# Order of the gate preparation on VectorE and ScalarE in a hybrid retention / HGRN2 step

### What does this kernel compute?

```python
q = silu(hq) * HG_DK ** -0.5                       # 8 heads of 128
f = lb + (1 - lb) * sigmoid(hf)                    # gate, one forward, one backward
# recurrence, forward and backward:  S_t = diag(f_t) S_{t-1} + k_t v_t^T,  o_t = S_t^T q_t
# with k = 1 - f, and b = cumsum(log f) inside a chunk:
a = einsum('bthk,bshk,btshk->bhts', q, k, exp(b_t - b_s))       # inside the chunk
o = einsum('bhts,bshv->bthv', a, v) + einsum('bthk,bhkv->bthv', q * exp(b), S)
S = exp(b_last) * S + einsum('bshk,bshv->bhkv', k * exp(b_last - b), v)
o_hg = head_rms(of + ob) * hg_norm_w * silu(hog)                # o_ret likewise with silu(rg)
merged = sigmoid(gr) * y_ret + sigmoid(gh) * y_hg
```

### Which lines change?

It touches the order of instructions on VectorE and ScalarE. No instruction's operation or shape changes, except that one table load of ScalarE is dropped.

- VectorE, preparation: the low parts are placed elsewhere. At slabs `hi` 0, `hog` 7 and `gh` 0 the loop's own split is skipped. Instead one stands after the key sum (for half 1 that is slab 120; for half 0 there is nothing left to do there), one after the decays' arguments (slab 89 or 121), one after the level-0 multiply (90 or 122). Before, slabs 89 and 120, 121 were split ahead of the clamp, 90 or 122 after the scans, 91 or 123 after the level arguments.
- VectorE: the level-0 arguments stand ahead of the decays' arguments, and the level-0 multiply moves from the end of unit 0 into the preparation, ahead of the decays' multiplies.
- ScalarE: the level-0 exponentials stand ahead of the four decay exponentials, behind the high part of slab n + 6 (90 or 122).
- ScalarE, gates: silu table and silu of `hog` at slab 128 (`rq` 1), silu of `rg` at slab 129 (`rk` 3); the load of the logarithm's table behind them is dropped (the output's own table loads at slab 131 stay).

```diff
@@ hg_prep_act
             act.preload_act_table_set(LOG_EXP_TABLE)
             split_act(act, n + LEAD + 1)
+            hg_level_act(act, f, 0)
             act.wait_ge(hg_pre, 2 * f + 2)
@@ hg_prep_dve
             dve.tensor_tensor(k_sum[:], flat(key[:, 0]), flat(key[:, 1]), ALU.add).then_inc(hg_ksum, 1)
+            split_dve(dve, n + LEAD - 1)
             dve.wait_ge(hg_ln, 2 * f + 1)
...
-            split_dve(dve, n + LEAD + 1)
             dve.wait_ge(hg_ln, 2 * f + 2)
...
             dve.tensor_tensor(key[:, 1], p_b[:, :, 0:P], key[:, 1], ALU.add).then_inc(hg_keyl, 1)
+            hg_arguments(dve, f, 0)
             if f:
                 mix_ready(dve, "hk0")
                 mix_ready(dve, "ho0")
-            dve.wait_ge(hg_keyl, 2 * f + 2)
...
-            hg_arguments(dve, f, 0)
-            split_dve(dve, n + LEAD + 2)
+            split_dve(dve, n + LEAD)
             mix_read(dve, "qT")
+            hg_level_dve(dve, f, 0)
+            split_dve(dve, n + LEAD + 1)
             dve.wait_ge(hg_decexp, f + 1)
...
+        def hg_level_dve(dve, f, u):
+            dve.wait_ge(hg_exp, LEVELS * f + u + 1)
+            dve.tensor_tensor(q_lev[:, u % 2, :], q_lev[:, u % 2, :], q_half(f), ALU.mult).then_inc(hg_qk, 1)
@@ hg_unit_dve
-            if v < LEVELS:
-                dve.wait_ge(hg_exp, LEVELS * f + v + 1)
-                dve.tensor_tensor(q_lev[:, v % 2, :], q_lev[:, v % 2, :], q_half(f), ALU.mult).then_inc(hg_qk, 1)
+            if 0 < v < LEVELS:
+                hg_level_dve(dve, f, v)
@@ hg_step_act
                     hg_prep_act(act, f, N[key_])
-                    hg_level_act(act, f, 0)
@@ ScalarE, loop over the mixer's slabs
                 hg_step_act(act, key_)
+                if key_ == ("rq", 1):
+                    act.preload_act_table_set(SILU_TABLE)
+                    gates_act(act, ACT.Silu, (("hog", silu_hog),))
                 if key_ == ("rk", 3):
-                    act.preload_act_table_set(SILU_TABLE)
-                    gates_act(act, ACT.Silu, (("hog", silu_hog), ("rg", silu_rg)))
-                    act.preload_act_table_set(LOG_EXP_TABLE)
+                    gates_act(act, ACT.Silu, (("rg", silu_rg),))
@@ VectorE, loop over the mixer's slabs
-                split_dve(dve, n + LEAD)
+                if (name, i) not in (("hi", 0), ("hog", 7), ("gh", 0)):
+                    split_dve(dve, n + LEAD)
```

### What does the profiler show before the change?

One profiled execution on the slowest core, in us unless ns is written; L12 is line 12 of the kernel. 1 busy time (PEld: TensorE's weight loads), 2 busy tenths in 40 slices (PEclk: granted clock), 3 DMA queues, 4 the chain that ended last, 5 costly groups with the idle time before them and its releaser, 6 DMA issues.

```text
span 917.3 us, 10598 instructions; the slowest of 8 cores (911.3 to 917.3 us)
## 1 busy us (share of the span) xinstructions
PE 848.3 (92%) x4009; PEld 704.8 (77%) x4009; DVE 622.1 (68%) x911; ACT 343.5 (37%) x471; POOL 83.5 (9%) x78
## 2 busy tenths in 40 slices
PE   4899999999999999996898999977989998979995
PEld 2788888888888888894886889866878886668884
DVE  3849766756566655468587555768649828979995
ACT  3231111001110001125645554455636447567882
POOL 0214221111211111220000000000000000000000
PEclk9599999999999999999899999997989999989999
DMA  8869855555555563231743344454426389979990
GB/s 247 256 189 321 277 184 184 185 182 193 207 199 181 186 234 108 95 112 46 260 145 107 100 139 177 161 160 140 138 76 217 115 263 343 292 262 323 339 309 23
DMA packets 49635, 176.04 MB, mean 192 GB/s; under 512 B 6288, under 2 KB 6576, under 8 KB 49456
## 3 DMA queue, kind: packets, MB, share of 16 engines
q1 hardware_dynamic: 48144, 170.77, 55.9%
q10 hardware_dynamic: 1440, 4.59, 1.3%
HBM read 172.70 MB, written 2.64 MB: 191 GB/s over the span
## 4 chain that ended last, share of the span: by engine, by line
PE 81%; DVE 10%; ACT 4%; issue 3%; DMA 2%; SPq 0%; POOL 0%; DVEq 0%; ACTq 0%; POOLq 0%
PE acc L443 45%; PE acc L475 8%; PE acc L491 8%; PE mix L1426 3%; PE acc L427 3%; DVE w_lo L371 3%; PE mix L475 3%; PE mix L565 1%; PE mix L1008 1%; ACT w_hi L359 1%; DMA c_col<-c_col_dram 1%; PE mix L499 1%; PE acc L456 1%; DMA raw<-w_dram 1%; PE mix L1024 1%
## 5 line engine op out<-in xcount | busy, mean ns | idle before, releaser
L371 DVE TENSOR_TENSOR w_lo<-raw,w_hi 128x1024 fp32r<-128x1024 f32 x183 | 221.3, 1224 | 90.6 <-ACT w_hi L359 57.9
L443 PE MATMUL acc<-h_hi,w_hi 128*128 128x512 f32 (+1 forms) x480 | 182.0, 379 | 6.4 <-DVE w_lo L371 6.4
L443 PE MATMUL acc<-h_lo,w_hi 128*128 128x512 f32 (+1 forms) x480 | 181.4, 378 | 0.0
L443 PE MATMUL acc<-h_hi,w_lo 128*128 128x512 f32 (+1 forms) x480 | 181.1, 377 | 0.0
L359 ACT ACTIVATE w_hi<-raw 128x1024 fp32r<-128x1024 f32 x109 | 113.4, 1054 | 33.4 <-DMA raw<-w_dram 14.0
L349 POOL TENSOR_SCALAR w_hi<-raw 128x1024 fp32r<-128x1024 f32 x74 | 83.3, 1126 | 329.7 <-PE acc L443 245.9
L443 PEld LDWEIGHTS acc<-h_hi,w_hi 128*128 128x128 f32 x480 | 91.7, 191 | 23.2 <-DVE w_lo L371 6.8
L443 PEld LDWEIGHTS acc<-h_lo,w_hi 128*128 128x128 f32 x480 | 91.6, 191 | 16.4
L443 PEld LDWEIGHTS acc<-h_hi,w_lo 128*128 128x128 f32 x480 | 91.5, 191 | 16.4
L535 DVE CUSTOM_DVE_ANT_0 dump<-ada_raw,c_row 128x1024 f32<-128x1024 f32 x64 | 93.8, 1466 | 0.5 <-DMA ada_raw<-ada_dram 0.5
L371 DVE TENSOR_TENSOR w_lo<-raw_late,w_hi 128x1024 fp32r<-128x1024 f32 x55 | 66.3, 1223 | 12.2 <-ACT w_hi L359 11.9
(11 more groups left out here) (311 smaller groups left out, 1319.0 us busy)
## 6 DMA issues: line engine op xcount, KB each, us to landing
raw<-w_dram SPq DMA_DIRECT2D x183, 512.0 KB, 5.3
ada_raw<-ada_dram SPq DMA_DIRECT2D x72, 512.0 KB, 4.7
raw_late<-w_dram SPq DMA_DIRECT2D x55, 512.0 KB, 9.4
x<-x_dram SPq DMA_DIRECT2D x4, 512.0 KB, 9.8
mod_rows<-mod_rows_dram SPq DMA_DIRECT2D x4, 512.0 KB, 6.1
hg_sin<-s_hg_dram SPq DMA_DIRECT2D x2, 512.0 KB, 5.7
out_hg_dram<-hg_attout ACTq DMA_DIRECT2D x2, 512.0 KB, 2.7
ret_sin<-s_ret_dram ACTq DMA_DIRECT2D x1, 1024.0 KB, 10.7
```

The costliest lines, as they stand in the source:

```text
L371: dve.tensor_tensor(w_lo[:, n % SLOTS, :], raw_of(n), w_hi[:, n % SLOTS, :].bitcast(F32), ALU.subtract).then_inc(lo_split, 1)
L443: done = pe.matmul(acc_of(key_)[:, 0:2 * P] if near else acc_of(key_), w[:, n % SLOTS, at * P:(at + 1) * P], r[:, k, :].rearrange("p (c t) ...
```

### How fast was the old version?

| | |
|---|---|
| median of 3 runs | 918.74 us (918.02 to 919.26) |
| the profiled execution's own time | 919.13 us |
| its span on the slowest core (core 0) | 917.3 us (911.3 to 917.3 over the cores) |
| TensorE busy | 848.3 us (92%) |
| VectorE busy | 622.1 us (68%) |
| ScalarE busy | 343.5 us (37%) |
| mean granted clock of TensorE, core 0 | 0.961 |

### Faster or slower?

New time over old: 0.9894, so faster.

The changed kernel took 909.5 us (median of 6 executions; 908.9, from 908.22 to 909.72, over the four in which no die ran at a lower granted clock, and only such executions are in the ratios and in the experiments' times here). Its ratio to the kernel before is 0.9894, with an interval of 0.9882 to 0.9907: 8.5 to 10.8 us of the 918.7 less. The forecast was 908.2 (range 905.0 to 912.0). The profiled execution took 908.22, against a sum of 908.6 for it. The page is that of core 4, now the slowest (span 906.4; 901.6 to 906.4 over the cores, where it was 911.3 to 917.3). The rows of before were those of core 0, so absolute times of the two can't be subtracted; durations and stalls can.

The account below looks back on a forecast made before the run. TensorE was taken to bound the kernel (81% of the span), so only its stalls and the restarts behind them counted. First half -0.35, second half 4.3, gates 6.5: about 10.5 us off 918.74, giving 908.2 (range 905.0 to 912.0).

Parts of the forecast that it names:

- Unit 1 and the first outside product of half 0: First half's preparation: level 1's arguments 1.95 us earlier, less a 2.3 us restart; net -0.35, bounds +0.25 and -1.15.
- VectorE in half 1: Second half's preparation: VectorE idle falls from 5.28 us to two waits of 0.35 each; level 1's arguments 3.98 earlier.
- Unit 2 of half 1: Second half, TensorE: stall of 5.2 us, start 6.6 earlier, less a 2.3 restart: 4.3 gained, bounds 3.5 to 4.9.
- the 0.9 us that I named for that case: Second half: extra gain if slab 122 is loaded when ScalarE asks; set to nought against an equal possible loss.
- the case I summed: Second half: slab 122's load still late, level exponentials behind its high part; 4.3 us gained.
- The gates: Ahead of the output: 4.96 us stall breaks into 1.2 and 0.3; 3.4 + 3.1 = 6.5 us gained, bounds 3.4 to 6.9.
- the restart that was saved: Output's 48 matmuls at the gates: slow-clock loss of 3.1 us spared, output taking 5.35 us.
- The small stalls: Rival at the gates: two short stalls count like one long one, 3.1 us lost, 911.3 us; chance 0.10.
- The load of slab 126: Rival, second half: this load takes 13.2 us, lands 3.6 late and delays level 1's multiply; 911.8 us, chance 0.08.
- Nothing downstream swallowed the gain: Rival behind the changed places: something such as the load stream sets its own pace; no change, 918.7 us, chance 0.03.
- More: Rival: short restarts (1.7 twice, 1.2 gained) and an early slab 122 (0.9); 906.1 us, chance 0.08.
- The price of a restart: Slow-clock loss behind a long TensorE stall: 2.3 us for a new one, bounds 1.7 to 3.1.

Follow-up runs that it names:

- e5: The changed kernel with the first half's preparation put back into its old order; 908.6 us, ratio 0.9883.
- e1: The kernel before with only the gates' part of the change; 912.1 us, ratio 0.9918.
- e4: The changed kernel with the dropped table load put back behind the silu of rg; 909.4 us, ratio 0.9889.
- e7: The changed kernel with VectorE's unit steps reordered, multiply first, and unit 1's step directly behind unit 0's; 904.7 us, ratio 0.9845.
- e9: e7 with ScalarE's outside-product copies ahead of level exponentials and slab 134's high part ahead of the silu table load; 902.0 us, ratio 0.9803.
- e10: e9 with ScalarE's silu table load and silu of hog moved behind the key copy out of bank 0; ratio 0.9868.

### Why was the prediction right, and where its terms were off?

**Unit 1 and the first outside product of half 0.** Forecast: no stall ahead of unit 1, 3.5 us ahead of the product, restart of 2.3, net -0.35. The stall is 3.74, the restart (1 - 0.51) x 3.5 = 1.7, the lower bound. The product begins 1.94 us earlier after slab 84 than before, as summed (1.95). From slab 84 to unit 0 of half 1 the median core went from 135.43 to 135.31: a gain of 0.12 instead of a loss, inside the bounds. e5 shows that it is worth nothing that the time can tell.

**VectorE in half 1.** Forecast idle 0.35 and 0.35; measured 0.49 and 0.19 on core 4, where slab 122 is late, and none on core 0.

**Unit 2 of half 1.** Forecast: stall 5.2, unit 2 earlier by 6.6, restart 2.3, 4.3 in all. The stall is 4.94. From unit 0 to unit 2, core 4 went from 24.33 to 17.87: 6.46 earlier. But the restart there was larger, 0.50 x 4.0 + 0.34 x 3.0 = 3.0, so this core won 3.5 (26.93 to 23.02 up to slab 124, less 0.4 of the restart that falls behind it). On core 0 unit 2 came 7.63 earlier and the restart cost 2.0, 5.65 in all, since slab 122 had landed before the exponentials behind it were needed; the 0.9 us that I named for that case and set to nought belong to such cores. The mean over the cores is 4.4. So the sum's 4.3 comes out as a mean of unlike cases: 5.5 to 5.7 on cores 0, 3 and 7, where the load was late before only; 3.5 on core 4, late both times, the case I summed; and 3.1 to 4.7 on cores 1, 2, 5 and 6, where ScalarE had waited 0.6 us at most before as well. How many cores fall in each changes from one execution to the next (in e5 the load was late on five, and the stretch up to slab 124 took 1.0 us more), so that the mean meets 4.3 so closely is in part luck.

**The gates.** Forecast: 1.2 and 0.3 us of stall, output 5.35, 3.4 + 3.1 = 6.5. Measured: 1.06 and 0.16, output 5.46, and from slab 124 to the output 3.5 less (31.5 to 28.1). The mis-sized term is the restart that was saved: 2.6 (8.1 to 5.5) in the mean over the cores, 2.8 on core 4, where I had 3.1. In all 6.1; e1 alone gives the same, 6.15. The small stalls didn't count like one long one (clock 1.00). The Trainium skill (TensorE: Matmul & The Clock Gate, HAM oscillation) tells of a kernel whose matmuls, broken by a wait for a transfer each time, restart throttled each time; here the trace agrees for the stalls of 3.74 and 4.94, which are waits for VectorE, while the two short ones and e4's 1.59 left the clock up.

**The rivals.** The load of slab 126 didn't come late: ScalarE split it without a wait. Nothing downstream swallowed the gain: the mean span fell by 10.9, the stretch by 10.8. "More" happened in part, on the cores with an early slab 122, but the slowest core sets the time, and in the profiled execution that is one where the load was late.

**What failed.** The price of a restart: I took 2.3, the mean of three old ones, for the two new ones, and core 0's 3.1 for the one that goes. The rows since give 1.7 in the first half, 2.0 and 3.0 in the second (cores 0 and 4), and 2.6 in the mean for the one that went. The errors had both signs and nearly cancelled, which is luck. The price isn't set by the stall's length: before the change, stalls of 4.96 or 4.97 us ahead of the output cost from 1.6 (core 6, output 7.09) to 2.95 (core 7, output 8.41), against 5.46 at full clock. Part of its size can be read in the windows of the changed kernel, of the end of the stall of 4.94 us and the matmuls behind it on core 0, then of the end of the same stall on core 4:

```profile
621.10:623.85 2.75, 0.00 (x0) 0.00 (x0) 2.74 (x7) 1.19 (x3) 0.00 (x0) 0.50 0.84 264
623.85:628.00 4.15, 4.11 (x20) 4.11 (x21) 3.21 (x7) 1.92 (x3) 0.00 (x0) 0.52 0.39 134
```

```profile
626.20:627.00 0.80, 0.00 (x0) 0.00 (x0) 0.76 (x2) 0.80 (x3) 0.00 (x0) 0.50 0.88 287
```

On core 0 the clock was at 0.50 for the last 2.75 us of the stall, where it costs nothing, and on core 4 only for the last 0.8, so more of the low clock fell on matmuls there. Why it falls sooner in one stall than in another of the same length stays open.

### What carries over to other kernels?

Follow a stall to what is late next, and price both it and the slow matmuls behind it: at the gates 3.5 us of stall brought 2.6 more with it, while in the first half a stall that only moved brought nothing. Before expecting a gain from an earlier operand, look at who frees the bank that the same matmul writes: in e7 and e9, on core 1, it came free 3.8 and 1.9 us after the operands were ready. And where eight cores differ by the landing of one load, compare like cores in one stretch of the profile; differences of a microsecond don't show in the time of the slowest.

### What did the runs show of the hardware?

The same stall has different prices. In e10 the output of cores 0 and 4 began behind stalls of 1.81 and 1.80 us, each after a slow stretch behind unit 7; it took 5.46 us on the one and 7.09 on the other. The windows, three rows of core 0 and then three of core 4, each for unit 7, the mostly idle stretch behind it and the start of the output, show granted clocks of 0.63, 0.81, 1.00 and of 0.59, 1.00, 0.60:

```profile
643.40:646.90 3.50, 3.46 (x14) 2.77 (x14) 0.63 (x1) 3.49 (x4) 0.00 (x0) 0.63 0.46 154
646.90:649.10 2.20, 0.42 (x1) 0.00 (x0) 1.88 (x3) 1.71 (x3) 0.00 (x0) 0.81 0.00 0
649.10:652.00 2.90, 2.87 (x25) 2.87 (x26) 2.87 (x4) 0.00 (x0) 0.00 (x0) 1.00 0.56 181
```

```profile
646.60:650.10 3.50, 3.49 (x13) 3.17 (x14) 0.59 (x1) 3.49 (x4) 0.00 (x0) 0.59 0.45 154
650.10:652.30 2.20, 0.40 (x2) 0.00 (x0) 1.91 (x3) 1.68 (x3) 0.00 (x0) 1.00 0.00 0
652.30:655.30 3.00, 3.00 (x16) 3.00 (x17) 2.97 (x4) 0.00 (x0) 0.00 (x0) 0.60 0.56 175
```

Whether a stall costs a restart can thus not be told from its length alone: 1.80 did on one core and 1.81 did not on another in the same execution.

A table load cost little more than its own row here: 1.28 us, the next activation 0.01 behind it, and 1.41 us of stall less when it was left out.
